# Gathering token rows as half rows on 128 partitions, and turning them with 64x64 quadrant products

### What is the reference?

```python
def route(xf, w_router, b_router):
    s = jax.nn.sigmoid((xf @ w_router).astype(jnp.float32))
    sel = s + b_router.astype(jnp.float32)
    grp = jnp.sum(lax.top_k(sel.reshape(-1, N_EXPERT_GROUPS, EXPERTS_PER_GROUP), 2)[0], -1)
    g_best = jnp.argmax(grp, axis=-1)
    in_grp = (jnp.arange(N_EXPERTS) // EXPERTS_PER_GROUP)[None, :] == g_best[:, None]
    _, e_idx = lax.top_k(jnp.where(in_grp, sel, NEG_INF), TOP_K)
    w = jnp.take_along_axis(s, e_idx, axis=-1)
    return e_idx, w / jnp.sum(w, -1, keepdims=True)

# moe_ffn, for the token rows xb of one expert e (D = 1024, D_EXPERT = 512):
h = jax.nn.silu(xb @ w_gate[e]) * (xb @ w_up[e])
y = h @ w_down[e]
# y times the gate is summed over a token's two experts, and then
x = layer_norm(DEEPNORM_ALPHA * x + y.reshape(B, S, D), ln_g[l, 2], ln_b[l, 2])
```

### What was edited?

A token row of 1024 values is now gathered as two half rows of 512: the first halves of an expert's 64 rows lie on partitions 0 to 63, the second halves on 64 to 127. The index column of the tokens therefore has 128 entries, with twice the row number and, on the upper partitions, one more. The turn takes 64x64 products with the identity, for each k one in the lower row and column half and one in the upper; all 16 are products, none is a transpose. ScalarE scales the rows in one instruction of 128 partitions in place of two of 64. The two gather buffers are the two halves of the columns of `xgt[:, 0, :]`, where they were the two halves of its partitions.

```diff
-        xg, xrow = xgt[:, 0, :], xgt[:, 1, :].rearrange("p (b c) -> p b c", b=2)
+        xg, xrow = (xgt[:, i, :].rearrange("p (b c) -> p b c", b=2) for i in range(2))
 ...
-                    last = nc.tensor.matmul(bank[6][0:CAP, 0:NE], ls.hit[:, k * NT + t, 0:CAP], ls.sel_rows[:, k, t, 0, :],
+                    last = nc.tensor.matmul(bank[6][:, 0:NE], ls.hit[:, k * NT + t, :], ls.sel_rows[:, k, t, 0, :],
 ...
-            nc.vector.tensor_scalar(tabs[0:CAP, :, 0], bank[6][0:CAP, 0:NE], float(OFF), None, ALU.add).then_inc(tokens_known, 1)
+            nc.vector.tensor_scalar(tabs[:, :, 0], bank[6][:, 0:NE], ls.row_off[:, 0:1], None, ALU.add).then_inc(tokens_known, 1)
 ...
+            xs_halves = xs_rows.rearrange("t (h c) -> (t h) c", h=2)
 ...
-                    link(pool, pool.iota(tokv[:, :], pattern=[[P, NT]], base=-OFF, channel_multiplier=1,
+                    link(pool, pool.iota(tokv[:, :], pattern=[[2 * P, NT]], base=-2 * OFF, channel_multiplier=2,
 ...
                     def rows_in(e):
                         pool.wait_ge(xgt_full, e - 1)
-                        pool.wait_ge(x_done, 2 * (e - 1))
-                        gather(xg[half[e % 2], :], tabs[0:CAP, e, 0:1]).then_inc(xg_here[e % 2], 16)
+                        pool.wait_ge(x_done, e - 1)
+                        gather(xg[:, e % 2, :], tabs[:, e, 0:1]).then_inc(xg_here[e % 2], 16)
 ...
-                    def turned_tokens(src, rows):
+                    def turned_tokens(src):
 
                         for k in range(KT):
-                            last = turn(bank[0][:, k * CAP:(k + 1) * CAP], src[rows, k:D:KT], rows, k == 0)
+                            for rows in half:
+                                last = turn(bank[0][rows, k * CAP:(k + 1) * CAP], src[rows, k:D // 2:KT], rows, True)
                         return last
 ...
-                        turned_tokens(xg, half[e % 2]).then_inc(xgt_full, 1)
+                        turned_tokens(xg[:, e % 2, :]).then_inc(xgt_full, 1)
 ...
-                        for h in range(2):
-                            nc.scalar.activation(xrow[half[h], e % 2, :], xg[half[e % 2], h * 512:(h + 1) * 512], ACT.Copy,
-                                                 scale=tabs[half[e % 2], e, 3:4].bitcast(F32)).then_inc(x_done, 1)
+                        nc.scalar.activation(xrow[:, e % 2, :], xg[:, e % 2, :], ACT.Copy,
+                                             scale=tabs[:, e, 3:4].bitcast(F32)).then_inc(x_done, 1)
```

More of the change, by code:

```diff
@@ L1433, in row_and_gate_columns, with tokens_read @@
             last.then_inc(tab_full, 1)
-        def tokens_read(dve, tabs, n):
+        def tokens_read(dve, tabs, ls, n):
             dve.wait_ge(tab_full, 2 * n - 1)
-            nc.vector.tensor_scalar(tabs[0:CAP, :, 0], bank[6][0:CAP, 0:NE], float(OFF), None, ALU.add).then_inc(tokens_known, 1)
+            nc.vector.tensor_scalar(tabs[:, :, 0], bank[6][:, 0:NE], ls.row_off[:, 0:1], None, ALU.add).then_inc(tokens_known, 1)
         def rows_and_gates_read(dve, tabs, ls, n):
@@ L1597, in hybrid_decoder_trunk @@
         ls2 = Lists(kept, free[7])
-        xf = free[8][:, 0:D]
+        xf = free[8][:, 0:D // 2]
         acc = ((6, 7), (3, 1), (2, 4), (5, 0))
@@ L1743, in routing @@
                     pool.wait_ge(lg_full, 2)
-                    link(pool, pool.memset(xg[:, :], 0.0))
+                    link(pool, pool.memset(xgt[:, 0, :], 0.0))
                     pool.wait_ge(oh_both, 2)
@@ L1752, in routing @@
                     limit = pool.alloc_register(name="first_limit")
-                    pool.reg_mov(limit, S - 1)
+                    pool.reg_mov(limit, 2 * S - 1)
                     pool.wait_ge(xs_out, 64)
                     pool.wait_ge(tokens_known, 1)
-                    pool.indirect_dma_start(xg[half[0], :], None, xs_rows[:, :],
-                                            bass.IndirectOffsetOnAxis(tabs[0:CAP, 0, 0:1].bitcast(U32), 0),
+                    pool.indirect_dma_start(xg[:, 0, :], None, xs_halves[:, :],
+                                            bass.IndirectOffsetOnAxis(tabs[:, 0, 0:1].bitcast(U32), 0),
                                             bounds_check=limit, oob_is_err=False).then_inc(xg_here[0], 16)
@@ L1772, in gather @@
                     def gather(dst, idx):
-                        return pool.indirect_dma_start(dst, None, xs_rows[:, :],
+                        return pool.indirect_dma_start(dst, None, xs_halves[:, :],
                                                        bass.IndirectOffsetOnAxis(idx.bitcast(U32), 0),
-                                                       bounds_check=below(S), oob_is_err=False)
+                                                       bounds_check=below(2 * S), oob_is_err=False)
                     def scatter(idx, src):
@@ L1782, in rows_in @@
                         pool.wait_ge(xgt_full, e - 1)
-                        pool.wait_ge(x_done, 2 * (e - 1))
-                        gather(xg[half[e % 2], :], tabs[0:CAP, e, 0:1]).then_inc(xg_here[e % 2], 16)
-                    gather(xg[half[1], :], tabs[0:CAP, 1, 0:1]).then_inc(xg_here[1], 16)
+                        pool.wait_ge(x_done, e - 1)
+                        gather(xg[:, e % 2, :], tabs[:, e, 0:1]).then_inc(xg_here[e % 2], 16)
+                    gather(xg[:, 1, :], tabs[:, 1, 0:1]).then_inc(xg_here[1], 16)
                     pool.wait_ge(tabs_done, 1)
@@ L1806, in body @@
                             pool.wait_ge(tabs_done, blk + 1)
-                            pool.tensor_tensor(tokc[0:CAP, :], tabs2[0:CAP, e, 0:1], zero_i[0:CAP, :], ALU.add).then_inc(f_cols, 1)
+                            pool.tensor_tensor(tokc[:, :], tabs2[:, e, 0:1], zero_i, ALU.add).then_inc(f_cols, 1)
                             pool.tensor_tensor(rowc[:, :], tabs2[:, e, 1:2], zero_i, ALU.add).then_inc(f_cols, 1)
@@ L1813, in body @@
                             pool.wait_ge(f_cols, g * 4)
-                            gather(xf[half[0], :], tokc[0:CAP, :]).then_inc(f_x, 16)
+                            gather(xf, tokc[:, :]).then_inc(f_x, 16)
                             pool.wait_ge(f_ys, g)
@@ L2086, in body @@
                             pe.wait_ge(f_x, g * 16)
-                            turned_tokens(xf, half[0]).then_inc(f_t, 1)
+                            nc.tensor.matmul(bank[4][:, 0:CAP], ident[half[0], :], ident[half[0], half[0]], start=True, stop=True)
+                            turned_tokens(xf).then_inc(f_t, 1)
                             pe.wait_ge(f_xt, g)
@@ L2272, in body @@
                             act.wait_ge(f_cols, g * 4)
-                            for h in range(2):
-                                nc.scalar.activation(xrow2[half[h], :], xf[half[0], h * 512:(h + 1) * 512], ACT.Copy,
-                                                     scale=coefc[half[0], :]).then_inc(f_xr, 1)
+                            nc.scalar.activation(xrow2, xf, ACT.Copy, scale=coefc[:, :]).then_inc(f_xr, 1)
                             act.wait_ge(f_gu, g)
@@ L2406, in routing @@
                                               .to_broadcast([P, TOP_K, NT * EPG]), ALU.mult))
-                    tokens_read(dve, tabs, 1)
+                    tokens_read(dve, tabs, ls, 1)
                     link(dve, V.tensor_reduce(wsel[:, 0:TOP_K, :].rearrange("p k t -> p (k t)"),
@@ L2450, in out_rows @@
                     def out_rows(e):
-                        dve.wait_ge(x_done, 2 * (e + 1))
+                        dve.wait_ge(x_done, e + 1)
                         if e >= 2:
@@ L2475, in body @@
                         slots_of(dve, ls2)
-                        tokens_read(dve, tabs2, blk + 1)
+                        tokens_read(dve, tabs2, ls2, blk + 1)
                         rows_and_gates_read(dve, tabs2, ls2, blk + 1)
@@ L2484, in body @@
                                 .then_inc(f_hr, 1)
-                            dve.wait_ge(f_xr, g * 2)
+                            dve.wait_ge(f_xr, g)
                             dve.wait_ge(f_cols, g * 4)
```

### What did one profiled run look like?

How to read it: one execution, slowest core, us unless ns; L and a number is a source line. 1 busy time by engine, 2 the same in 40 slices (tenths; PEclk the granted TensorE clock), 3 DMA queues, 4 the chain that set the end, 5 groups by cost and what they waited for, 6 DMA issues and landing times.

```text
span 1134.2 us, 15977 instructions
## 1 busy us (share of the span) xinstructions
PE 1060.9 (94%) x6710; PEld 535.4 (47%) x6710; DVE 347.0 (31%) x732; ACT 272.5 (24%) x538; POOL 84.9 (7%) x132
## 2 busy tenths in 40 slices
PE   9999999999898999999999899999999898898896
PEld 4444455567654544566446544444444333333332
DVE  0179622334654554104236311111111111011116
ACT  2431122234454500023202211111212111011123
POOL 2000100000000000100000111111111101101100
PEclk9999999999999999999999899999999989889999
DMA  7112220222024230844625999999999999999996
GB/s 274 34 47 80 106 76 2 76 76 77 1 77 149 73 114 1 322 159 163 251 75 195 370 404 406 402 401 399 389 394 390 393 390 390 404 390 405 396 414 247
DMA packets 57607, 266.79 MB, mean 235 GB/s; under 512 B 7152, under 2 KB 8304, under 8 KB 32704
## 3 DMA queue, kind: packets, MB, share of 16 engines
q1 hardware_dynamic: 51344, 256.54, 58.9%
q0 software_dynamic: 4960, 8.15, 2.2%
q10 hardware_dynamic: 1232, 1.07, 0.3%
HBM read 257.60 MB, written 16.25 MB: 241 GB/s over the span
## 4 chain that ended last, share of the span: by engine, by line
DMA 31%; PE 23%; DVE 3%; issue 1%; ACT 1%; SPq 0%; DVEq 0%; ACTq 0%
DMA ring<-in_w_exp_up 9%; DMA kT<-in_w_exp_up 6%; DMA mixT<-in_w_exp_down 6%; DMA avq<-in_w_exp_up 5%; DMA lists<-in_w_exp_down 5%; PE cpair L2021 3%; PE bank L2031 3%; PE bank L1861 2%; PE bank L1841 2%; PE tpair L2021 2%; PE tpair L1861 1%; PE bank L1834 1%; PE cpair L1861 1%; PE tpair L1841 1%; PE cpair L1841 1%
## 5 line engine op out<-in xcount | busy, mean ns | idle before, releaser
L2021 PE MATMUL cpair<-ring,xgT 128*64 128x512 f32 x344 | 113.9, 593 | 7.3 <-DMA ring<-in_w_exp_up 3.0
L2240 ACT ACTIVATE hs<-cpair 64x512 f32<-64x512 f32 x21 | 12.4, 589 | 236.9 <-PE cpair L2021 236.9
L2457 DVE SCALAR_TENSOR_TENSOR ye<-bank,tabs,xgt 128x512 f32<-128x512 f32 x31 | 23.3, 751 | 137.7 <-PE bank L2031 137.7
L2021 PEld LDWEIGHTS cpair<-ring,xgT 128*64 128x64 f32 x344 | 35.4, 137 | 58.3 <-issue 58.3
L922 PE MATMUL bank<-xT,ring 128*128 128x512 f32 x128 | 60.9, 606 | 0.0
L2443 DVE TENSOR_TENSOR hs<-cpair,hs 64x512 f32<-64x512 f32 x21 | 14.6, 693 | 151.6 <-ACT hs L2240 151.6
L2021 PE MATMUL tpair<-ring,xgT 128*64 128x512 f32 x168 | 57.1, 594 | 3.9 <-DMA ring<-in_w_exp_up 1.3
L1778 POOL DMA_INDIRECT y_rows<-ye,tabs x30 | 30.5, 1017 | 379.8 <-DVE ye L2457 367.7
L365 PE MATMUL bank<-xT,ring 128*128 128x512 f32 x112 | 48.5, 593 | 0.0
L2247 ACT ACTIVATE xgt<-xgt,tabs 64x512 f32<-64x512 f32 x64 | 46.0, 719 | 1.6
L941 PE MATMUL tpair<-ring,mixT 128*128 128x512 f32 x96 | 42.0, 593 | 0.0
(11 more groups left out here) (474 smaller groups left out, 1914.2 us busy)
## 6 DMA issues: line engine op xcount, KB each, us to landing
ring<-in_w_exp_up SPq DMA_DIRECT2D x32, 1024.0 KB, 11.3
ring<-in_w_exp_gate SPq DMA_DIRECT2D x32, 1024.0 KB, 11.2
ring<-in_w_exp_down SPq DMA_DIRECT2D x16, 1024.0 KB, 11.2
ring<-in_w_in SPq DMA_DIRECT2D x6, 2048.0 KB, 8.1
ring<-in_w_mem_kv SPq DMA_DIRECT2D x4, 2048.0 KB, 10.0
opening<-in_w_exp_gate SPq DMA_DIRECT2D x8, 1024.0 KB, 11.6
mixT<-in_w_exp_down SPq DMA_DIRECT2D x8, 1024.0 KB, 10.9
mixT<-in_w_exp_gate SPq DMA_DIRECT2D x8, 1024.0 KB, 11.2
```

Source lines behind the costliest of these rows:

```text
L2021: last = nc.tensor.matmul(bank[b][m * CAP:(m + 1) * CAP, :], xt[:, k, :], w(m, h)[:, j * DE:(j + 1) * DE], start=(k == 0), stop=(k == KT - 1))
```

### How long did it take before?

| | before |
|---|---|
| time, median of 3 runs | 1135.5 us (1135.04 to 1139.44) |
| the profiled execution's own time | 1135.91 us |
| its span | 1134.2 us |
| TensorE busy | 1060.9 us (94%) |
| VectorE busy | 347.0 us (31%) |
| ScalarE busy | 272.5 us (24%) |
| GpSimd busy | 84.9 us (7%) |
| mean granted TensorE clock | 0.974 |
| DMA | 266.79 MB, mean 235 GB/s |

### What did the forecast say?

The weight stream at 405 GB/s was taken to bound the expert stage, hiding the longer turn. A later first release (about 1 us) and more gather packets (about 0.5 us) gave 1135.5 + 1.5 = 1137 us, range 1132 to 1150.

### Faster or slower?

New time over old: 0.9885, so faster.

The kernel after takes 1122.21 us (median of 4 runs, 1122.09 to 1123.96) against 1136.35 us before in the same comparison: a ratio of 0.9885, 95% interval 0.9862 to 0.9907, or 14 us faster. The forecast was 1137 us, with a range of 1132 to 1150.

A forecast was written before the change was run, and what follows sets the result against it.

The forecast's parts named there:

- What bounds the stage: In the 32 experts, the weight stream ends last, at 405 GB/s with the DMA engines full; TensorE is ahead.
- some 1.0 us per expert ahead: TensorE time per expert that costs nothing: about 31 us of waiting for weights over 31 experts.
- the 2.7 that it used: TensorE's lead per expert in us: 13.5 us of TensorE against about 16 us for six weight pieces.
- The price of the turn: Each expert's turn goes from 1.48 to 2.3 us, +0.8 us, hidden inside the 1.0 us of free TensorE time.
- The feared case of row groups that load one after the other: In the turn, loads don't overlap: 4.4 us per turn, 59 us stay, time 1195 us; slower in all 0.26.
- The later first release: Buffers are first released later, which reaches the end of the kernel: about 1 us.
- the step that failed: Gathered rows need twice as many packets, about 0.5 us at the end; weight stream taken at 405 GB/s.
- the way to faster: A gather over 128 partitions spreads better over the DMA engines: 4 to 6 us at most, chance 0.10.

### Why was the prediction wrong?

**What bounds the stage: right, as long as the gather is the old one.** The forecast had the weight stream end last, with TensorE some 1.0 us per expert ahead of it. It had this from 16 us per expert for the stream, although six pieces of 1.05 MB at its 405 GB/s make 15.5, and from 13.5 us for TensorE. Over the long window the stream takes 16.7 us per expert (143.39 MB in 380 us), and TensorE takes 13.8 on average of five experts; the difference of 2.9 us is close to the 2.7 that it used. With the new turn alone, the old gather kept, the kernel took 1137.02 us against 1136.34 (ratio 1.0004, 0.9992 to 1.0017): a longer turn was hidden.

**The price of the turn: nearly right in size.** The forecast was 2.3 us in place of 1.48, from 0.13 us for a pair of strided passes in two row groups. The trace has 2.07 us, or 0.6 us more per expert in place of 0.8. With the old gather and the new turn, a pair starts every 0.12 us. The feared case of row groups that load one after the other, with a time of 1195 us, didn't come: there the products of the two groups start 0.01 us apart.

**The later first release: two to three times the forecast size, and small beside the gain.** The forecast allowed 1 us for buffers that come free later at the start of the stage. The load that waits for the first expert's gate/up products is issued at 646.00 us after and at 644.18 before, 1.8 us later; part of that is a granted clock of 0.69 between 636 and 640 us, where the kernel before had 1.00. The next release, of down weights, comes 4.2 us later (653.65 against 649.45). From 600 to 660 us the DMA moves 299 GB/s in place of 319, 1.2 MB less, which is an estimated 2.9 us at 416 GB/s.

**The gather: the step that failed.** The forecast held the rate of the stream fixed, charged the gather 0.5 us "for twice as many packets", and gave a gather that spreads better over the DMA engines, which it named as the way to faster, 4 to 6 us at most and a chance of 0.10. Neither figure was worked out from a measurement. The number of packets didn't double: GpSimd's queue has 4,960 packets before and after, since two half rows of 2 KB share one packet of 4,096 bytes. And the rate wasn't fixed. The old gather, 64 indices to 64 partitions, made the weight packets that ran beside it last 406 to 436 ns on average in place of 313 for two microseconds in every expert; that held the stream at 396 GB/s. With the gather over 128 partitions it runs at 416 GB/s, 5% more over a stage of some 460 us. So the term for the gather had the wrong sign, and the bound on the gain was three times too low: the new gather with the old turn measured 18.4 us faster.

**The main cause, shown.** The kernel is faster because one gather of 128 indices hardly slows the weight stream, and a gather of 64 does. With the old turn and all else of the change (the new gather, its index table and the single ScalarE instruction) the kernel took 1117.91 us, ratio 0.9832 (0.9807 to 0.9857), at 416 GB/s, which is 18.4 us faster than the 1136.34 us before. With the complete change but each gather issued as two, of 64 indices and 2 KB rows each, the kernel took 1137.09 us, ratio 1.0004 (0.9989 to 1.0020), at 398 GB/s: the whole gain is lost. So the cause is the gather; it isn't the length of a row, not ScalarE's single instruction and not the products.

**What of 64 partitions costs.** One gather of 128 indices whose valid rows all land on partitions 0 to 63 left the stream at 412 GB/s, with 1.5% of weight packets over 345 ns; the same kernel with the rows on both halves ran at 418 GB/s with 0.6% (both took at most 32 tokens per expert). The trace doesn't put this difference beside the gather: in the two microseconds in which a gather of 64 indices lengthens weight packets by 56 to 123 ns, they are 1 to 5 ns longer with the rows on the lower half and 5 to 7 with the rows on both. The loss thus hangs on the shape of the gather, 64 destinations or 128, and not on where its rows land. The number of indices and the number of partitions that it names were not varied apart.

Why the shape matters is open. The Trainium skill, page "SBUF — State Buffer", section "Door 1: The DMA port swizzle", puts partitions 0 to 63 on 8 of the 16 ports by which DMA writes SBUF, and 64 to 127 on the other 8. The Trainium skill, same page, section "Can I just issue two DMAs to hit both halves?", says that only one transfer over all 128 partitions reaches all 16. The gather issued as two, 398 GB/s against 416, agrees with that. The Trainium skill, page "DMA: Bandwidth & Descriptors", section "The descriptor swizzle", has each of the 16 engines write one port of its own in a transfer to 128 partitions. If a gather of 128 is shared out in the same way, it keeps engines off each other's ports even if its valid rows are all in one half, with which the weight packets beside such a gather, 1 to 5 ns longer, agree. A gather of 64 that all 16 engines serve would put two engines on a port, and a weight packet would wait behind it. That last link is argued, not shown: the records don't say which DMA engine carried a packet. Even and odd experts, whose old gathers went to different halves, show the same slow packets (101 and 123 ns longer in the worst microsecond); two halves with 8 ports each would give that, but it doesn't decide.

**Why not all 18 us arrive.** With a faster stream TensorE has less room. In the complete change an expert takes it 14.05 us, it waits for no weights at all, and the chain of the stage is TensorE to the end: the last gate/up piece lands at 1083.1 us, and TensorE reaches it at 1087.05, 3.9 us later. The stream needs 15.9 us per expert even now (150.54 MB in 380 us), more than TensorE's mean of 14.4; TensorE ends last all the same, because the weights of the first experts lie in memory when it starts on them. With the old turn it needs 13.5 us and the stream ends last again: the last piece lands at 1079.98 us and its products begin at 1080.12. The difference of the two kernels is 1122.2 - 1117.9 = 4 us. So the same turn that costs nothing beside the slow stream (1.0004) costs 4 us beside the fast one. The forecast added its terms as if they didn't touch each other.

### What carries over to other kernels?

A DMA share of 100% says that the engines are never idle, not that they are at their rate: compare the GB/s of two windows, and the duration of like packets beside and away from other traffic. Here a small indirect DMA to 64 partitions slowed a large stream by far more than its own bytes; where you can, shape such a DMA for all 128 partitions, half a row on each, even if an engine then has a little more to do. And when a change speeds up what bounds a stage, work that was free there has to be priced again.

### What did the runs show of the hardware?

- Gathers of 64 indices (about 0.13 MB per expert) beside a weight stream: 396 GB/s with one of 4 KB rows per expert, 398 with two of 2 KB rows; one gather of 128 indices with the same data: 416 GB/s.
- Scatters over 128 partitions from the same queue, of about the same size, lengthened weight packets in their first microsecond by only 3 to 5 ns even before the change; the gathers of 64 by 93 to 123 ns on average over two microseconds.
- One gather of 128 indices lengthened them by 1 to 7 ns, wherever its valid rows landed.
- Two rows of 2 KB travel as one packet of 4,096 bytes: GpSimd's queue has 4,960 packets with one gather of 64 rows of 4 KB per expert and with one of 128 rows of 2 KB. Such a packet takes 159 to 160 ns (median in the window from 700 to 1080 us).
- 32 passes of 64x64 float32 products with a strided stationary operand, alternating between two row groups, take 2.07 us: 0.12 us per pair.
